# Softmax weights applied by a diagonal matrix in the transposing matmul instead of by tensor_scalar passes

## The chip, the cores and the metric

The kernel runs on one core of a Trainium2 chip. The metric is the device time of one execution in microseconds, the median over several executions. Lower is better.

## The reference

Two layers of a hybrid decoder are computed for a prompt of 1024 tokens and for 8 sample tokens. The part that matters here is the prompt side of the sparse attention (NSA) of layer 0: 8 query heads, 2 key/value heads, head size 64, and three branches with their own keys and values: compressed (cmp), selected (slc) and sliding window (win).

```
def masked_softmax(s, mask):
    ...
    e = jnp.exp(s - m)
    d = jnp.sum(e, axis=-1, keepdims=True)
    return e / jnp.where(d > 0, d, 1.0)
...
o = sum over branches of gate[branch] * einsum('bkgtn,bnkd->btkgd', p[branch], v[branch])
```

So for each token and head, the exponentials of a branch are multiplied by gate / sum of that branch, transposed, and multiplied by the values; the three branches are added.

## The kernel before

One core does all of the work. PE is TensorE, DVE is VectorE, ACT is ScalarE, POOL is GpSimd, SP is SyncE. Each engine has its own instruction stream in a fixed order, and semaphores tie them together. The change lies in the prompt attention. A **unit** is one head (j, half) and one block i of 128 query tokens, with the tokens on the partitions. There are 64 units, i from 7 down to 0, eight for each i. Two units in a row are a **pair**, m = 0 to 31. A pair of block i has b blocks of up to 128 key columns: i+1 of slc, min(i+1, 5) of win and one of cmp (63 columns), so b = 14, 13, 12, 11, 9, 7, 5 and 3 for i = 7 down to 0. They are handled in groups of two.

Stages of a unit n, with their lines:

- PE `first(n)` (L2487, L2488): the scores in f16, a high and a low part, into PSUM banks 0 to 3. Only one unit's scores fit there, so its slc part waits until DVE has read the slc part of the unit before.
- DVE `biased(n)` (L1753): adds the distance table, takes the minimum for the softmax, writes f32 to the slot SS[n % 6]; three pieces, slc, win and cmp.
- ACT `exponential(n)` (L1194): exp in place, three pieces, with the three sums in DG.
- DVE `weighted(n)`: reciprocal of the sums (L1784), times the gates (L1792; for i = 0 L1789 and L1790, where the cmp weight is also multiplied by VALID), signal rg_here. For odd n DVE then multiplies the three pieces of the slot by the three weights (L1798). For even n POOL does this (L892).
- PE `second(m)`: for each group, four transposes (L2537: the slot's 128x128 block is the stationary operand, the f32 identity the moving one) into one of three PSUM banks (4, 5, 7). ACT copies them to f16 (L1218, the high part), DVE makes the rest (`low_part`, L1774), and two groups later PE multiplies both by the values (`values`, L2522 and L2523), into bank 6. It also issues the scores of units 2m+4 and 2m+5 in mid-pair and near the end.
- ACT copies one half of the head outputs (L1203), and DVE adds the other (`heads_sum(m-1)`, L1764) behind the first low part of the next pair. The first value matmul of a pair waits for this.

Order of the work on DVE in a pair: biased(2m+3), weighted(2m+2), low part 0, heads_sum(m-1), low parts; at the middle group biased(2m+4) stands ahead of the low part and weighted(2m+3) behind it. ACT runs exponential(2m+3) ahead of the middle group's copy and exponential(2m+4) at the end. POOL also splits four rows of the other mixer's output into f16 parts (`mix_parts`, L882 and L884) behind units 28, 36, 44 and 52. After the last pair the projection begins (L2177).

Of the kernel before, what the change touches and what calls it, by code (L numbers as in the profile page):

```python
# [21 lines left out]
ALU = mybir.AluOpType  # L22
# [4 lines left out]
P = 128  # L27
# [156 lines left out]
def program(nc, x, wk8, wdn, small, cst, hmask, s_hgrn, wgate, pages, cmp_t, slc_kt, slc_v, win_kt, win_v, state_win,  # L184
            w1, w2, pe_t, csn, bias_w, bias_s, tri, table, table_c, s_ff, w_ff, s_sc, w_sc,
            o_y, o_hgrn_p, o_hgrn_s, o_cmp_p, o_slc_p, o_win_p, o_cmp_s, o_slc_s, o_win_s, o_sc, o_ff):
    with ExitStack() as ctx:
# [3 lines left out]
        def sem(name):  # L191
            return ctx.enter_context(nc.semaphore(name))
# [10 lines left out]
        PS = ctx.enter_context(nc.psum_tensor("PS", [P, 8, 512], F32))  # L203
        ident, mean_d, mean_v, ones = (cs[:, n, :] for n in range(4))

        def reg(at0, *shape):
            n = 1
            for s in shape:
                n *= s
            v = R[:, at0:at0 + n]  # L210
            if len(shape) == 2:
                v = v.rearrange("p (a b) -> p a b", b=shape[1])
            if len(shape) == 3:
                v = v.rearrange("p (a b c) -> p a b c", b=shape[1], c=shape[2])
            return v
# [25 lines left out]
        GT = reg(32408, NC + 1, 3 * HB)  # L241
# [44 lines left out]
        NSL, VALID = CSN[:, 320:328], CSN[:, 328:329]  # L286

        TAB, TABC = reg(15416, T + 640), reg(28096, NC, 64)
        SS = [reg(17080 + n * 1728, 1728) for n in range(4)] + [xf[:, n * 1728:(n + 1) * 1728] for n in range(2)]
        PRODUCT = 1024.0  # L290
        OTHER = reg(26608, 2 * P)
        NG, DG, RG = (reg(26552 + 18 * n, 6, 3) for n in range(3))

        U = [reg(WK + n * (2 * TT + 2), TT + 2) for n in range(2)]
# [93 lines left out]
        vl_here = sem("vl_here")  # L388
        th_here = sem("th_here")
        oth_here = sem("oth_here")  # L390
        pw_pool = sem("pw_pool")
        qh_here = sem("qh_here")
        ql_here = sem("ql_here")
        vw_in = sem("vw_in")
# [22 lines left out]
        rg_here = sem("rg_here")  # L417
        t_full = sem("t_full")
# [4 lines left out]
        ptw_here = sem("ptw_here")  # L423
        ob_here = sem("ob_here")
        rd_here = sem("rd_here")
        pw_here = sem("pw_here")
        up_in = sem("up_in")
        y_here = sem("y_here")
        silu_here = sem("silu_here")
# [130 lines left out]

        units = [(i, j + 2 * two, half) for i in reversed(range(NC)) for two in range(HA // 2) for half in range(2) for j in range(2)]
        SCORES, TURNED = 6, 4

        def by_pool(n):

            return n % 2 == 0

        def weigh_turn(n):

            return sum(by_pool(k) == by_pool(n) for k in range(n))  # L570

        TURN_BANKS = (4, 5, 7)
        group_at = [0]
# [3 lines left out]
        def spans(i):  # L577

            return ((1, slice((NC - 1 - i) * P, T)), (2, slice(T + (4 - min(i, 4)) * P, T + 640)),
                    (0, slice(T + 640, T + 640 + NCP)))  # L580
# [250 lines left out]
        def _(pool):  # L831
# [52 lines left out]
                pool.tensor_tensor(MX[k][:, 1, :], mix[:, k, :], MX[k][:, 0, :], ALU.subtract).then_inc(mix_a, 1)  # L884

            for n in range(len(units)):
                i = units[n][0]
                if by_pool(n):
                    pool.wait_ge(rg_here, n + 1)
                    for c, cols in spans(i):  # L890
                        part = SS[n % SCORES][:, cols]
                        ins = pool.tensor_scalar(part, part, RG[:, n % SCORES, c:c + 1], None, ALU.mult)  # L892
                    ins.then_inc(pw_pool, 1)
                if n in (28, 36, 44, 52):
                    mix_parts((n - 28) // 8)

# [491 lines left out]
        def _(dve):  # L1388
# [388 lines left out]
            def weighted(n):  # L1777

                if n >= len(units):
                    return  # L1780
                i, j, half = units[n]
                rg = RG[:, n % SCORES, :]
                dve.wait_ge(ex_here, n + 1)
                dve.reciprocal(rg, DG[:, n % SCORES, :]).then_inc(rd_here, 1)  # L1784
                dve.wait_ge(rd_here, n + 1)
                h = j + 4 * half
                gate = GT[:, i, 3 * h:3 * h + 3]
                if i == 0:
                    dve.scalar_tensor_tensor(rg[:, 0:1], rg[:, 0:1], VALID, gate[:, 0:1], ALU.mult, ALU.mult)  # L1789
                    dve.tensor_tensor(rg[:, 1:3], rg[:, 1:3], gate[:, 1:3], ALU.mult).then_inc(rg_here, 1)  # L1790
                else:
                    dve.tensor_tensor(rg, rg, gate, ALU.mult).then_inc(rg_here, 1)  # L1792
                if by_pool(n):
                    return
                dve.wait_ge(rg_here, n + 1)
                for c, cols in spans(i):
                    part = SS[n % SCORES][:, cols]
                    ins = dve.tensor_scalar(part, part, rg[:, c:c + 1], None, ALU.mult)  # L1798
                ins.then_inc(pw_here, 1)

            biased(0)
            biased(1)
# [348 lines left out]
        def _(pe):  # L2151
# [352 lines left out]
            def second(m):  # L2504
                i, _, half = units[2 * m]
                bl = blocks(i)

                def values(g):
                    turn = group_at[m] + g
                    pe.wait_ge(t_free, turn + 1)  # L2510
                    if g == 0 and m:
                        pe.wait_ge(pv_free, m)
                    if g == m == 0:
                        pe.wait_ge(vl_here, 6)
                    for b, (kind, t, _) in enumerate(bl[2 * g:2 * g + 2]):
                        high, low = (PT[:, turn % TURNED, n, 2 * b * P:2 * (b + 1) * P] for n in range(2))
                        if kind == "cmp":
                            v, high, low = VPC[0:NCP, half, :], high[0:NCP], low[0:NCP]
                        else:
                            v = VP[:, ("slc", "win").index(kind), t, half, :]  # L2520
                        out = PS[:, 6, 0:2 * P]
                        pe.matmul(out, v, high, start=(g == b == 0), stop=False, skip_group_check=True)  # L2522
                        ins = pe.matmul(out, v, low, start=False, stop=(2 * g + b == len(bl) - 1), skip_group_check=True)  # L2523
                    return ins

                for n in (2 * m, 2 * m + 1):
                    pe.wait_ge(pw_pool if by_pool(n) else pw_here, weigh_turn(n) + 1)
                for g in range(groups[i]):
                    turn = group_at[m] + g
                    if g == groups[i] // 2:  # L2530
                        first(2 * m + 4)
                    if turn >= 3:
                        pe.wait_ge(t_free, turn - 2)
                    for b, (kind, _, c) in enumerate(bl[2 * g:2 * g + 2]):
                        rows_out = NCP if kind == "cmp" else P
                        for k in range(2):
                            ins = pe.transpose(PS[0:rows_out, TURN_BANKS[turn % 3], (2 * b + k) * P:(2 * b + k + 1) * P],  # L2537
                                               SS[(2 * m + k) % SCORES][:, c:c + rows_out], ident)
                    ins.then_inc(t_full, 1)
                    if g >= 2:  # L2540
                        values(g - 2)
                first(2 * m + 5)
                if groups[i] > 1:
                    values(groups[i] - 2)
                values(groups[i] - 1).then_inc(pv_full, 1)
# [293 lines left out]
```

## Time and profile before

| | us |
|---|---|
| median of 3 runs | 2778.16 |
| lowest and highest | 2777.63 and 2779.33 |
| profiled execution, its time | 2780.29 |
| profiled execution, its span | 2778.6 |
| PE, DVE, ACT, POOL busy in the span | 2596.5, 1801.8, 1080.8, 732.0 |

The profile is of one execution. Its mean granted clock of TensorE was 0.975 of full speed. Busy time is a share of the span on each engine; matmuls are pipelined and their ends are modelled, so consecutive records overlap and a run of them is best read from start to start. In a group of instructions the form is out<-in with partitions x elements; idle time stands with what ended it. L-numbers are lines of the kernel before.

### The profile page before, as it was taken

The page shows a single profiled execution, that of the slowest core. Times are in us where ns is not written, and L with a number is a line of the kernel's source. Part 1 is how long each engine was busy: PE and PEld are TensorE (multiplying, and loading weights), DVE is VectorE, ACT ScalarE, POOL GpSimd, SP SyncE. Part 2 cuts the span into 40 slices and gives each one's busy share as a digit, 9 for nine tenths or more (in the row PEclk, how much of TensorE's full clock was granted, in tenths as well). Part 3 has the DMA queues.
Part 4 walks back from the last instruction along what each step waited for, and adds up shares of the span by engine and source line. Part 5 has one row for each costly group of instructions (what it writes and reads, how often), then busy time and mean ns, then how long its engine had stood idle before and what let it go on. Part 6 is the DMA issues. An engine that isn't in the chain of part 4 may idle for free.

```text
span 2778.6 us, 47340 instructions
## 1 busy us (share of the span) xinstructions
PE 2596.5 (93%) x18601; PEld 1858.0 (67%) x18601; DVE 1801.8 (65%) x2588; ACT 1080.8 (39%) x1568; POOL 732.0 (26%) x729
## 2 busy tenths in 40 slices
PE   7888888899787799999999999999999999999996
PEld 4667667655565556677678668666666686687675
DVE  7364665425999845786675778533447676785687
ACT  7464654321777733332332334211123323332332
POOL 1240403313444400333231432011102332332321
PEclk9989999999999889999999999999999999999998
DMA  4222223355000031111111112111111111111112
GB/s 159 69 70 70 66 67 120 99 182 150 1 1 1 1 114 53 49 38 65 53 46 62 46 53 66 54 45 53 54 46 54 42 65 46 53 46 60 54 44 84
DMA packets 118132, 173.73 MB, mean 63 GB/s; under 512 B 17505, under 2 KB 86482, under 8 KB 117586
## 3 DMA queue, kind: packets, MB, share of 16 engines
q1 hardware_dynamic: 97218, 150.90, 16.4%
q0 software_dynamic: 3792, 12.58, 1.4%
q10 hardware_dynamic: 16960, 8.16, 1.0%
q8 instruction: 93, 1.52, 0.2%
q14 instruction: 69, 0.57, 0.1%
HBM read 161.47 MB, written 14.30 MB: 63 GB/s over the span
## 4 chain that ended last, share of the span: by engine, by line
PE 70%; DVE 14%; SPq 5%; issue 5%; ACT 5%; DMA 1%; POOL 1%; DVEq 0%; ACTq 0%; POOLq 0%
PE PS L2177 49%; PE PS L2646 12%; ACT xT L1021 3%; DVE R L1774 2%; PE PS L2224 2%; SPq L673 2%; PE PS L2289 1%; SPq L676 1%; DVE R L1753 1%; SPq L592 1%; SPq L587 1%; PE PS L2522 1%; PE PS L2460 1%; DVE R L2071 1%; DVE W L1927 1%
## 5 line engine op out<-in xcount | busy, mean ns | idle before, releaser
L2177 PE MATMUL PS<-hT,R 128*128 128x344 f16 x9936 | 1460.5, 310 | 20.2 <-DVE R L648 17.7
L2177 PEld LDWEIGHTS PS<-hT,R 128*128 128x128 f16 x9936 | 973.4, 98 | 503.1 <-issue 19.9
L642 ACT ACTIVATE R<-W 128x1024 f16<-128x1024 f32 x158 | 166.4, 1054 | 709.8 <-PE PS L2177 664.7
L2646 PE MATMUL PS<-R 128*128 128x258 f16 x3360 | 372.9, 273 | 2.3 <-DVE xT L1946 2.2
L2646 PEld LDWEIGHTS PS<-R 128*128 128x128 f16 x3360 | 325.8, 97 | 48.8 <-DVE xT L1946 4.0
L648 DVE SCALAR_TENSOR_TENSOR R<-W,R 128x1024 f16<-128x1024 f32 x158 | 228.5, 1447 | 138.6 <-ACT R L642 138.1
L1900 DVE SCALAR_TENSOR_TENSOR R<-R 128x1024 f32<-128x1024 f32 x192 | 265.3, 1382 | 18.2 <-ACT R L1277 12.8
L916 POOL COPY R<-R 128x2 f32<-128x2 f32 x88 | 92.4, 1050 | 624.1 <-DVE R L2071 624.1
L2071 DVE SCALAR_TENSOR_TENSOR R<-PS,R 128x1032 f32<-128x1032 f32 x88 | 108.2, 1229 | 218.8 <-PE PS L2177 218.7
L924 POOL TENSOR_TENSOR R<-R 128x516 f16<-128x516 f32 (+2 forms) x82 | 185.4, 2274 | 231.1 <-ACT R L1288 231.1
L2177 PE MATMUL PS<-R 128*128 128x344 f16 x1368 | 202.6, 311 | 6.6 <-DVE R L2046 2.9
L2177 PEld LDWEIGHTS PS<-R 128*128 128x128 f16 x1368 | 134.3, 98 | 74.5 <-DVE R L2046 3.6
L1288 ACT ACTIVATE R<-R 128x1548 f16<-128x1548 f32 (+2 forms) x88 | 84.9, 991 | 193.7 <-DVE R L2040 127.6
L908 POOL TENSOR_TENSOR xT<-xT,R 128x516 f32<-128x516 f32 x66 | 97.6, 1505 | 220.6 <-ACT R L1297 220.6
L1946 DVE SCALAR_TENSOR_TENSOR xT<-PS,xT 128x516 f32<-128x516 f32 x132 | 91.2, 694 | 93.5 <-PE PS L2646 85.4
L1021 ACT ACTIVATE xT<-xT 64x1024 f32<-64x1024 f32 x64 | 124.9, 1952 | 46.6 <-DMA xT<-cmp_t 42.3
L2522 PE MATMUL PS<-R 128*128 128x256 f16 (+1 forms) x296 | 76.9, 281 | 56.4 <-DVE R L1774 33.4
L1480 DVE SCALAR_TENSOR_TENSOR R<-PS,R 128x1032 f32<-128x1032 f32 x26 | 32.0, 1230 | 130.9 <-PE PS L2177 130.9
L892 POOL TENSOR_SCALAR R<-R 128x63 f32<-128x63 f32 (+8 forms) x66 | 79.9, 1225 | 138.1 <-DVE R L1792 127.8
L1277 ACT ACTIVATE R<-R 128x1032 f32<-128x1032 f32 x88 | 101.6, 1154 | 29.9 <-DVE R L2071 29.9
L1774 DVE SCALAR_TENSOR_TENSOR R<-PS,R 128x512 f16<-128x512 f32 (+1 forms) x160 | 99.3, 644 | 12.6 <-ACT R L1218 11.4
L2003 DVE TENSOR_TENSOR R<-R 128x516 f32<-128x516 f32 x88 | 101.7, 1175 | 2.2
(314 smaller groups left out, 3080.1 us busy)
## 6 DMA issues: line engine op xcount, KB each, us to landing
W<-wk SPq DMA_DIRECT2D x154, 512.0 KB, 3.3
xT<-cmp_t SPq DMA_DIRECT2D x256, 64.0 KB, 1.8
xT<-x SPq DMA_DIRECT2D x16, 516.0 KB, 7.7
W<-wdn SPq DMA_DIRECT2D x16, 512.0 KB, 3.6
W<-wdn SPq DMA_DIRECT2D x16, 384.0 KB, 3.1
W<-wdn SPq DMA_DIRECT2D x16, 320.0 KB, 2.9
o_y<-hT SPq DMA_DIRECT2D x6, 688.0 KB, 3.4
o_win_s<-state_win POOLq DMA_DIRECT2D x1, 4088.0 KB, 23.9
```

The lines of the kernel that those rows point to most:

```text
L642: act.activation(to[:, n, 0, :], W[:, n, :], ACT.Copy, scale=UNIT).then_inc(wh_here, 1)
L648: dve.scalar_tensor_tensor(to[:, n, 1, :], W[:, n, :], UNIT, to[:, n, 0, :], ALU.mult, ALU.subtract).then_inc(w_split, 1)
L924: pool.tensor_tensor(z[:, 1], raw, z[:, 0], ALU.subtract).then_inc(z_here, 1)
L1021: act.activation(XD[64 * i:64 * i + 64, :, g, :], XS[64 * g:64 * g + 64, i], ACT.Copy).then_inc(sides_here, 1)
L1277: act.activation(Y[n], U[n][:, 2:2 + TT], ACT.Copy, scale=FW[:, k, 2:3]).then_inc(ps_free[(u + k) % 2], 1)
L1774: dve.scalar_tensor_tensor(PT[:, turn % TURNED, 1, 0:cols], PS[:, TURN_BANKS[turn % 3], 0:cols], PRODUCT, PT[:, turn % TURNED, 0, 0:cols], ...
L1900: own.up(dve.scalar_tensor_tensor(y[:, 0:T], row[:, r:r + T], weight(r), y[:, 0:T], ALU.mult, ALU.add))
L2003: ins = dve.tensor_tensor(turned(to), turned(one), turned(other), ALU.subtract)
L2071: dve.scalar_tensor_tensor(three(U[n][:, 2:2 + TT]), wide(u + k), 1 / UNIT, three(RS), ALU.mult, ALU.mult).then_inc(u_here, 1)
L2177: ins = pe.matmul(wide(u)[:, m, :], weights[half], src[:, other, m * TW:(m + 1) * TW], start=(first and half == other == 0), stop=(last an ...
L2522: pe.matmul(out, v, high, start=(g == b == 0), stop=False, skip_group_check=True)
L2646: ins = pe.matmul(out[:, m, :], WB[:, n, half, q * P:(q + 1) * P], rows[:, other, m * HW:(m + 1) * HW], start=(n in (0, 1, 4) and q == hal ...
```

## The change

DVE keeps only the reciprocal, and waits, from unit 6 on, until POOL has read the slot's reciprocals of six units ago. POOL multiplies them by the gates into RW (four slots of three), for i = 0 also by VALID, and then multiplies the f32 identity, repeated three times, by the three weights: a row of three 128x128 diagonal matrices, DIAG (four slots). Before that it waits, from unit 4 on, for the transposes of the pair two before. No engine multiplies the slots any more. In `second`, PE waits for both diagonals of the pair, and each transpose becomes a plain f32 matmul with the diagonal of its branch in place of the identity, which transposes and weighs at once. Shown by the lines before and after:

```
@@ -289,6 +289,8 @@
         SS = [reg(17080 + n * 1728, 1728) for n in range(4)] + [xf[:, n * 1728:(n + 1) * 1728] for n in range(2)]
         PRODUCT = 1024.0
         OTHER = reg(26608, 2 * P)
+        DIAG = reg(28880, 4, 3 * P)
+        RW = reg(30416, 4, 3)
         NG, DG, RG = (reg(26552 + 18 * n, 6, 3) for n in range(3))
 
         U = [reg(WK + n * (2 * TT + 2), TT + 2) for n in range(2)]
@@ -388,7 +390,6 @@
         vl_here = sem("vl_here")
         th_here = sem("th_here")
         oth_here = sem("oth_here")
-        pw_pool = sem("pw_pool")
         qh_here = sem("qh_here")
         ql_here = sem("ql_here")
         vw_in = sem("vw_in")
@@ -423,7 +424,8 @@
         ptw_here = sem("ptw_here")
         ob_here = sem("ob_here")
         rd_here = sem("rd_here")
-        pw_here = sem("pw_here")
+        rv_here = sem("rv_here")
+        diag_here = sem("diag_here")
         up_in = sem("up_in")
         y_here = sem("y_here")
         silu_here = sem("silu_here")
@@ -561,14 +563,6 @@
         units = [(i, j + 2 * two, half) for i in reversed(range(NC)) for two in range(HA // 2) for half in range(2) for j in range(2)]
         SCORES, TURNED = 6, 4
 
-        def by_pool(n):
-
-            return n % 2 == 0
-
-        def weigh_turn(n):
-
-            return sum(by_pool(k) == by_pool(n) for k in range(n))
-
         TURN_BANKS = (4, 5, 7)
         group_at = [0]
         for i, _, _ in units[::2]:
@@ -884,13 +878,20 @@
                 pool.tensor_tensor(MX[k][:, 1, :], mix[:, k, :], MX[k][:, 0, :], ALU.subtract).then_inc(mix_a, 1)
 
             for n in range(len(units)):
-                i = units[n][0]
-                if by_pool(n):
-                    pool.wait_ge(rg_here, n + 1)
-                    for c, cols in spans(i):
-                        part = SS[n % SCORES][:, cols]
-                        ins = pool.tensor_scalar(part, part, RG[:, n % SCORES, c:c + 1], None, ALU.mult)
-                    ins.then_inc(pw_pool, 1)
+                if n >= 4:
+                    pool.wait_ge(t_full, group_at[n // 2 - 1])
+                i, j, half = units[n]
+                h = j + 4 * half
+                gate, rg = GT[:, i, 3 * h:3 * h + 3], RW[:, n % 4, :]
+                pool.wait_ge(rd_here, n + 1)
+                pool.tensor_tensor(rg, RG[:, n % SCORES, :], gate, ALU.mult).then_inc(rg_here, 1)
+                pool.wait_ge(rg_here, n + 1)
+                if i == 0:
+                    pool.tensor_scalar(rg[:, 0:1], rg[:, 0:1], VALID, None, ALU.mult).then_inc(rv_here, 1)
+                    pool.wait_ge(rv_here, n - len(units) + 9)
+                pool.tensor_tensor(DIAG[:, n % 4, :].rearrange("p (c q) -> p c q", q=P),
+                                   ident.unsqueeze(1).to_broadcast([P, 3, P]),
+                                   rg.unsqueeze(2).to_broadcast([P, 3, P]), ALU.mult).then_inc(diag_here, 1)
                 if n in (28, 36, 44, 52):
                     mix_parts((n - 28) // 8)
 
@@ -1779,24 +1780,10 @@
                 if n >= len(units):
                     return
                 i, j, half = units[n]
-                rg = RG[:, n % SCORES, :]
+                if n >= SCORES:
+                    dve.wait_ge(rg_here, n - SCORES + 1)
                 dve.wait_ge(ex_here, n + 1)
-                dve.reciprocal(rg, DG[:, n % SCORES, :]).then_inc(rd_here, 1)
-                dve.wait_ge(rd_here, n + 1)
-                h = j + 4 * half
-                gate = GT[:, i, 3 * h:3 * h + 3]
-                if i == 0:
-                    dve.scalar_tensor_tensor(rg[:, 0:1], rg[:, 0:1], VALID, gate[:, 0:1], ALU.mult, ALU.mult)
-                    dve.tensor_tensor(rg[:, 1:3], rg[:, 1:3], gate[:, 1:3], ALU.mult).then_inc(rg_here, 1)
-                else:
-                    dve.tensor_tensor(rg, rg, gate, ALU.mult).then_inc(rg_here, 1)
-                if by_pool(n):
-                    return
-                dve.wait_ge(rg_here, n + 1)
-                for c, cols in spans(i):
-                    part = SS[n % SCORES][:, cols]
-                    ins = dve.tensor_scalar(part, part, rg[:, c:c + 1], None, ALU.mult)
-                ins.then_inc(pw_here, 1)
+                dve.reciprocal(RG[:, n % SCORES, :], DG[:, n % SCORES, :]).then_inc(rd_here, 1)
 
             biased(0)
             biased(1)
@@ -2523,8 +2510,7 @@
                         ins = pe.matmul(out, v, low, start=False, stop=(2 * g + b == len(bl) - 1), skip_group_check=True)
                     return ins
 
-                for n in (2 * m, 2 * m + 1):
-                    pe.wait_ge(pw_pool if by_pool(n) else pw_here, weigh_turn(n) + 1)
+                pe.wait_ge(diag_here, 2 * m + 2)
                 for g in range(groups[i]):
                     turn = group_at[m] + g
                     if g == groups[i] // 2:
@@ -2533,9 +2519,11 @@
                         pe.wait_ge(t_free, turn - 2)
                     for b, (kind, _, c) in enumerate(bl[2 * g:2 * g + 2]):
                         rows_out = NCP if kind == "cmp" else P
+                        branch = ("cmp", "slc", "win").index(kind)
                         for k in range(2):
-                            ins = pe.transpose(PS[0:rows_out, TURN_BANKS[turn % 3], (2 * b + k) * P:(2 * b + k + 1) * P],
-                                               SS[(2 * m + k) % SCORES][:, c:c + rows_out], ident)
+                            ins = pe.matmul(PS[0:rows_out, TURN_BANKS[turn % 3], (2 * b + k) * P:(2 * b + k + 1) * P],
+                                            SS[(2 * m + k) % SCORES][:, c:c + rows_out],
+                                            DIAG[:, (2 * m + k) % 4, branch * P:(branch + 1) * P], start=True, stop=True)
                     ins.then_inc(t_full, 1)
                     if g >= 2:
                         values(g - 2)
```

## Rows read from the trace of the kernel before

**Rows 1.** stretches between head sums: length, busy PE, PEld, DVE, ACT, POOL, PEclk, DMA share, GB/s

```profile
719.03:754.50 35.47, 28.69 (x228) 21.08 (x228) 31.85 (x82) 26.38 (x61) 15.34 (x10) 1.00 0.01 1
754.50:799.46 44.96, 35.54 (x288) 26.54 (x288) 40.30 (x108) 33.42 (x81) 18.87 (x13) 1.00 0.00 1
799.46:838.35 38.89, 33.49 (x272) 24.76 (x272) 37.04 (x104) 31.09 (x77) 17.39 (x13) 1.00 0.01 1
838.35:876.59 38.24, 30.56 (x254) 22.83 (x255) 36.52 (x104) 28.95 (x77) 19.32 (x15) 1.00 0.01 1
876.59:910.37 33.78, 26.96 (x212) 20.28 (x210) 31.65 (x100) 24.75 (x73) 16.91 (x15) 0.95 0.00 1
910.37:938.98 28.61, 21.26 (x177) 15.78 (x174) 26.06 (x96) 20.89 (x70) 14.23 (x16) 0.94 0.01 2
938.98:963.45 24.47, 15.74 (x130) 10.93 (x130) 21.38 (x96) 16.85 (x67) 11.67 (x16) 0.93 0.00 1
963.45:981.30 17.85, 12.71 (x60) 6.74 (x60) 11.16 (x60) 9.32 (x39) 3.64 (x7) 0.51 0.47 182
```

**Rows 2.** who waited for whom, 698 to 982 us: total us, times, longest

```profile
PEld PS L2522 <- DVE R L1774: 70.3, 68, 3.4
```

**Rows 3.** timeline, VectorE, three head sums in a row: start us, us

```profile
847.56 0.41 DVE L1764 SCALAR_TENSOR_TENSOR R<-PS,R 64x256 f32<-64x256 f32 x1
...
858.98 0.43 DVE L1764 SCALAR_TENSOR_TENSOR R<-PS,R 64x256 f32<-64x256 f32 x1
...
867.81 0.41 DVE L1764 SCALAR_TENSOR_TENSOR R<-PS,R 64x256 f32<-64x256 f32 x1
```

**Rows 4.** timeline, 887 to 892 us, VectorE, GpSimd and TensorE

```profile
887.22 1.04 POOL L882 CAST R<-R 128x1032 f16<-128x1032 f32 x1
...
887.35 0.93 DVE L1792 TENSOR_TENSOR R<-R 128x3 f32<-128x3 f32 x1
...
888.32 2.45 DVE L1798 TENSOR_SCALAR R<-R 128x512 f32<-128x512 f32 x1
...
888.35 2.14 POOL L884 TENSOR_TENSOR R<-R 128x1032 f16<-128x1032 f32 x1
...
891.98 0.28 PE L2522 MATMUL PS<-R 128*128 128x256 f16 x1 [3.15 <-DVE R L1774]
```

**Rows 5.** groups of instructions by line, VectorE, 693 to 982 us: busy us, mean ns

```profile
L1798 DVE TENSOR_SCALAR R<-R 128x63 f32<-128x63 f32 (+8 forms) x66 | 28.3, 485 | 0.8
...
L1798 DVE TENSOR_SCALAR xT<-xT,R 128x63 f32<-128x63 f32 (+8 forms) x30 | 14.6, 543 | 0.4
...
L1792 DVE TENSOR_TENSOR R<-R 128x3 f32<-128x3 f32 x56 | 10.4, 186 | 1.9
```

**Rows 6.** timeline, TensorE, runs of f32 matmuls: an earlier stage, then the transposes

```profile
104.50 1.73 PE L2289 MATMUL PS<-R 128*128 128x128 f32 x14
106.06 0.27 PE L2291 MATMUL PS<-cs,R 128*128 128x128 f32 x1
...
845.52 1.47 PE L2537 MATMUL PS<-cs,R 128*128 128x128 f32 x12
```

**Rows 7.** timeline, TensorE, two value matmuls in a row

```profile
841.19 0.27 PE L2522 MATMUL PS<-R 128*128 128x256 f16 x1
...
841.30 0.27 PE L2523 MATMUL PS<-R 128*128 128x256 f16 x1
```

**Rows 8.** timeline, start of a pair of i=4

```profile
845.79 0.82 DVE L1753 CUSTOM_DVE_ANT_0 xT<-PS,R 128x640 f32<-128x640 f32 x1
...
848.11 0.27 PE L2522 MATMUL PS<-R 128*128 128x256 f16 x1 [1.12 <-DVE R L1764]
```

**Rows 9.** groups of instructions by line and shape, GpSimd, whole run

```profile
L917 POOL COPY R<-R 128x8 f32<-128x8 f32 x88 | 20.2, 229 | 0.0
...
L892 POOL TENSOR_SCALAR R<-R 128x384 f32<-128x384 f32 x4 | 4.9, 1242 | 8.1 <-DVE R L1792 8.1
```

**Rows 10.** timeline, GpSimd, the first weighing

```profile
699.87 5.57 POOL L892 TENSOR_SCALAR R<-R 128x1024 f32<-128x1024 f32 x3 [42.49 <-DVE R L1792]
```

## The prediction, made before the changed kernel had run

> **What bounds the kernel now.** I read the busy time by stretch first. The change touches only the prompt attention, from about 700 to 981 us of a span of 2778.6 us, so everything else keeps its time. Each stretch in [rows 1] runs from one head sum (L1764) to another and holds the pairs of one token block i: three pairs for i=7 in the first, four in each other one, and the last has three periods of i=0 and the tail. Divided by four they give the period of a pair: 11.8 us for i=7 (35.47/3), 11.2, 9.7, 9.6, 8.4, 7.2 and 6.1 us down to i=1, some 5.1 us for i=0. VectorE is busy for 90% of the time down to i=2 (36.52 of 38.24 us for i=4); TensorE's busy time is lower, and it includes the tails of matmuls that overlap. Then the waits: TensorE's largest wait is for the low part that VectorE makes, 70.3 us in 68 waits [rows 2]. So VectorE's queue sets the pace here, and TensorE has slack.
>
> Third, the periods are not all alike. One of four in each of i=4, 3, 2 and 1 is long: 11.42 us between the first two head sums of [rows 3], 8.83 us between the next two. The timeline names the cause for i=3: VectorE's tensor_scalar over 512 columns takes 2.45 us and the 128x3 multiply before it 0.93 us while GpSimd runs the conversion of mix rows (L882, L884), and TensorE then waits 3.15 us for a low part [rows 4]. Against the three other pairs of each block, these four cost 2.5, 3.8, 2.9 and 2.8 us: 12.0 us in all (each stretch of [rows 1] less four times the mean of its three short periods, 8.94, 7.50, 6.42 and 5.42 us).
>
> **Removed from VectorE.** The 96 tensor_scalars of the odd units go (28.3 + 14.6 us), and so do the gate multiplies, 10.4 us for 56 [rows 5]. Some 56 us leave the engine that sets the pace. The four collisions go with them: what GpSimd's two-input instruction held up was exactly L1798 and L1792, and both are gone. VectorE keeps the score pass, the low parts, the head sums and a reciprocal per unit. Per pair of b blocks of 128 columns that is about 0.57b + 1.3 us, 9.2 us for i=7 (b=14): it stops being the bound.
>
> **Added to TensorE, the term that decides.** A transpose becomes a real f32 matmul. The 12 transposes of the second line of [rows 6] go out one per 0.109 us ((1.47-0.27)/11). The f32 matmuls of L2289, also 128x128 weights by 128 columns, leave 14 records from 104.50 to 106.06 us, 0.111 us each; the code issues seven there, so a real f32 matmul is two records and 0.223 us. Transposes are 592 in all (2 x 4 x 74 blocks). 592 x (0.223-0.111) = 66 us more for TensorE. The Trainium skill speaks against this edit more strongly: "TensorE: Matmul & The Clock Gate" (Terms) makes transpose mode four times faster for FP32, and "FP8 and Floating Point Precision" (TensorE Precision Notes) gives true FP32 four passes; by four times today's pace the sum would be some 200 us instead of 66. The trace shows two times, and the row is this very shape, so I take 66.
>
> Whether those 66 us show depends on the pair. A value matmul takes 0.109 us for 256 columns [rows 7], and scores run at the same rate, twice over (b-1)x128+63 columns for each of two units. TensorE's own work per pair is then 0.66b - 0.1 us before and 0.88b - 0.1 us after: 12.2 us for i=7, 11.3, 10.4, 9.5, 7.8, 6.0, 4.3 and 2.5 us down to i=0 (b = 14, 13, 12, 11, 9, 7, 5, 3). From i=7 to i=3 that alone is above the present short period (11.8, 11.2, 9.7, 8.9, 7.5 us). TensorE becomes the bound, and what it still waits comes on top. At a pair's start three groups are transposed, then the first value matmul waits for the low part and the head sum: 1.12 us now [rows 8]. The extra 12 x 0.112 = 1.3 us of transposes cover that, but the delay on the other side remains: the score pass of a unit (1.7 us at i=4 from its pieces of 0.82 us, 2.1 at i=7), reciprocal 0.2, low part 0.6 and head sum 0.4 make 2.9 to 3.4 us from the last low part, and the exponential on ScalarE ends at about the same place and delays the first copy; TensorE has 3.0 to 3.2 us of work there. Bounds are 0 and today's 1.12 us; I take 0.4 to 0.9, mean 0.6. After: 12.9, 12.2, 10.8, 10.1 and 8.25 us, so +1.1, +1.0, +1.1, +1.1 and +0.75 a pair, times four, **+20 us**.
>
> **Added to GpSimd, and the new wait.** It loses the tensor_scalars of the even units and gets 64 gate multiplies and 64 diagonals, 128x384 with both inputs in SBUF. The trace has no such instruction with repeated operands. Its neighbours: 2.14 us for a two-input 1032 columns [rows 4], which scales to 0.8 plus a start-up of 0.1 to 0.4; one-input 384 columns with a pointer scalar 1.24 us, and 0.23 us for 8 columns [rows 9]. The diagonal is 0.9 to 1.3 us, I take 1.0, nearest to the two-input row; the small multiply 0.2 to 0.46, I take 0.25; semaphores 0.25. So 1.5 us from reciprocal to diagonal (1.2 to 2.0), 3 us a pair: below every period. It is off the path for i=7 to 3, where the second unit's reciprocal comes in mid-pair. In short pairs a loop closes: first transposes 0.9 (now doubled), ScalarE copy 0.7, low part 0.7, head sum 0.4, score pass of the next unit, another low part, reciprocal 0.2, GpSimd 1.5, and the next pair's first transpose. For i=2 this sums to 7.0 us, for i=1 to 6.0 us, against 6.4 and 5.4 now: +0.6 each. At i=0 the granted clock is 0.51 [rows 1], so the doubled first group costs 1.8 instead of 1.1 us and the loop is about 6.6 us against 5.3, less if the clock is up: +4.5 us with the tail. Together **+9.5 us**. The mix-row conversion (1.04 + 2.14 us, [rows 4]) stands in GpSimd's queue between the diagonals of units 28 and 29, 36 and 37, and so on: covered for i=4 and 3, late by 0.7 and 1.7 us for i=2 and 1: **+2.4 us**. The added wait on t_full for a free slot (two pairs back) and VectorE's on rg_here (six units back) are long satisfied: nothing, unless GpSimd fell a whole pair behind.
>
> **Start.** Now the first weighing takes 5.57 us on GpSimd [rows 10] and the first transpose starts at 705.5. After, unit 1's exponential (ends 701.6), reciprocal and 1.5 us of GpSimd give 703.5: **-2 us**.
>
> **Sum.** +20 + 9.5 + 2.4 - 12 - 2 = +18 us, rounded down to +17 for overlap between the terms. The profiled execution took 2780.3 us (span 2778.6), the median is 2778.2, 2 us lower: 2797 us on the profiled one, **2795 us** for the median. No DMA moves; the reload of x hangs on the last pairs and has slack before the next norm.
>
> **Rivals.**
> 1. *TensorE absorbs it* (chance 0.20). If the residual wait at pair start is 0 and GpSimd needs 1.1 us, the long pairs cost only +8 us and the short ones +4, against -14: about 2777 us, not slower. It decides where the first value matmul stands: if the low part is ready when the third group of transposes ends, this holds. For it: TensorE idles 1.12 us there today. Against: ScalarE and VectorE chains are as long as TensorE's doubled work. A warmer clock would add to it: TensorE's idle times of the collisions (3.15 us in [rows 4]) fall in the three stretches with a granted clock of 0.93 to 0.95, and the last one is granted 0.51 [rows 1], 1.2 of 2.4 GHz for nearly all of it; full clock at i=0 is worth some 3 us.
> 2. *GpSimd is late* (0.15). With 2.0 us or more per unit the loops of i=2 to 0 gain another 0.5 us or more each, and the mix rows push a diagonal out by 2 us in four pairs: 2803 to 2812 us.
> 3. *The f32 matmul keeps the transpose's pace* (0.03). Then VectorE's relief is paid out: periods fall to about 9.5 us for i=7, total near 2745 us. The two records per matmul speak against it.
> 4. *The four-times rule of the skill* (0.02): some 130 us slower. L2289 speaks against it.
>
> My forecast has 0.60.
>
> **How the numbers follow.** 0.2% is 5.6 us, about what a measurement can tell. Faster: 0.03 from rival 3, 0.08 from rival 1's lower half. Same: 0.12 from rival 1 and 0.02 from the forecast's lower edge. Slower: the rest, 0.75. The range takes the forecast with its bounds (wait 0 to 1.1, GpSimd 1.2 to 2.0: +4 to +30), most of rival 1 and rival 2: 2775 to 2810.
>
> **What would show it.** The matmuls of the changed line should be about 1184 records at 0.111 us; TensorE waits for L1774 should fall from 100 us to some 30; the head sums of i=7 should lie 12.9 us apart, of i=4 10.1 us apart and without an 11 us one; L1798-like stretching should be gone; GpSimd's diagonal should be near 1.0 us, and the first transpose near 703.5 us. I am wrong if the i=7 period stays under 12.2 us (then the records are cheaper), or if the periods of i=2 and 1 shrink (then the GpSimd loop doesn't close).

## Result and profile after

| | before | after |
|---|---|---|
| median, us | 2778.7 | 2797.4 |
| lowest and highest, us | 2777.6 to 2779.8 | 2796.3 to 2805.4 |
| profiled execution, its time and span | 2780.3, 2778.6 | 2805.4, 2803.7 |
| attention stage in it, first reciprocal to last head sum | 699.3 to 981.3: 282.0 | 708.0 to 1005.5: 297.5 |
| span behind that stage | 1797.3 | 1798.2 |

The ratio after to before is 1.0073, 95% interval 1.0054 to 1.0092: slower by 0.7%. The profiled execution of after is its slowest one. Its attention stage starts 8.7 us later than before's, in work that the change doesn't touch; over the profiles of this study the first reciprocal stands anywhere from 697.5 to 708.0 us. So below the stage's own length is compared: 297.5 against 282.0 us, +15.5 us. It repeats far better than the whole: the periods of i=7 to 4 came out within 0.02 us in three kernels that share the changed TensorE stream.

The first view is the busy time by stretch again, with the columns of [rows 1]; each stretch goes from head sum to head sum (L1765 now) and holds the same pairs.

```profile
727.18:765.59 38.41, 38.41 (x316) 31.48 (x315) 28.17 (x67) 27.08 (x61) 6.15 (x12) 1.00 0.00 1
765.59:813.37 47.78, 47.78 (x395) 39.24 (x394) 35.74 (x88) 34.35 (x81) 8.20 (x16) 1.00 0.01 1
813.37:857.64 44.27, 44.27 (x371) 36.35 (x370) 32.59 (x84) 31.96 (x77) 8.20 (x16) 1.00 0.00 1
857.64:897.95 40.31, 40.31 (x337) 32.74 (x336) 30.05 (x84) 29.95 (x77) 11.35 (x18) 1.00 0.01 2
897.95:931.28 33.33, 33.33 (x283) 27.77 (x282) 25.07 (x81) 25.39 (x73) 11.35 (x18) 1.00 0.01 1
931.28:959.57 28.29, 27.36 (x239) 22.27 (x237) 19.69 (x77) 21.77 (x71) 11.34 (x18) 1.00 0.00 1
959.57:983.26 23.69, 20.25 (x172) 14.69 (x170) 14.50 (x73) 16.86 (x67) 12.12 (x21) 1.00 0.01 1
983.26:1005.50 22.24, 17.03 (x78) 10.15 (x78) 8.01 (x41) 9.54 (x39) 6.45 (x15) 0.64 0.51 186
```

TensorE's records leave no gap down to i=3 (38.41 of 38.41 us), VectorE has fallen from 90% to 73% for i=7 and 75% for i=6. The bound has changed engines. The three stretches with a clock of 0.93 to 0.95 in [rows 1] are at 1.00 now.

The waits of the stage after (columns of [rows 2], 700 to 1008 us) say the same from the other side:

```profile
DVE R L1775 <- ACT R L1219: 80.3, 99, 4.3
ACT R L1219 <- PE PS L2524: 79.8, 139, 2.8
...
PEld PS L2524 <- POOL R L892: 9.5, 12, 1.5
...
PEld PS L2509 <- DVE R L1775: 3.1, 7, 1.1
```

TensorE's wait for low parts was 70.3 us [rows 2] and is 3.1 us. All seven of these waits stand behind 930 us, in the short pairs. Now ScalarE waits for TensorE, and VectorE for ScalarE, 80 us each. New is a wait of TensorE for GpSimd's diagonal (L892 of this kernel), 12 times, 11 of them behind 930 us.

Groups of instructions (the columns of [rows 5]) show the added work. The first row, from the page, and the second are the real f32 matmuls, by the slots that they read; all but the first come from the view by shape, 690 to 1020 us:

```profile
L2524 PE MATMUL PS<-R 128*128 128x128 f32 (+1 forms) x812 | 115.6, 286 | 4.3 <-POOL R L892 4.1
...
L2524 PE MATMUL PS<-R,xT 128*128 128x128 f32 x332 | 47.5, 286 | 1.8 <-POOL R L892 1.8
...
L892 POOL TENSOR_TENSOR R<-cs,R 128x384 f32<-128x384 f32 x64 | 53.1, 829 | 5.0
...
L887 POOL TENSOR_TENSOR R<-R 128x3 f32<-128x3 f32 x64 | 12.6, 196 | 247.1 <-DVE R L1786 246.8
```

The line has 1184 records (812, and 372 on the slots in xT, of which the 332 full ones are shown; the other 40 are of the 63-column block), two for each of 592 products. A diagonal takes 0.83 us and the gate multiply 0.20 us.

Third, TensorE's timeline in a pair of i=7, first the three groups at its start, then one group in the middle, with the value matmuls behind each; the last line is VectorE's head sum in the same pair:

```profile
737.58 3.17 PE L2524 MATMUL PS<-R,xT 128*128 128x128 f32 x24
740.73 0.27 PE L2509 MATMUL PS<-R 128*128 128x256 f16 x1
740.84 0.27 PE L2510 MATMUL PS<-R 128*128 128x256 f16 x1
741.04 0.28 PE L2509 MATMUL PS<-R 63*128 63x256 f16 x1
...
744.14 1.06 PE L2524 MATMUL PS<-R,xT 128*128 128x128 f32 x8
745.03 0.27 PE L2509 MATMUL PS<-R 128*128 128x256 f16 x1
...
740.15 0.43 DVE L1765 SCALAR_TENSOR_TENSOR R<-PS,R 64x256 f32<-64x256 f32 x1
```

Eight records take 0.89 us from start to start, 0.111 each, as the stage of [rows 6] did. The wait of 1.12 us in front of the first value matmul [rows 8] is almost gone. In the pairs of i=7 to i=4 this matmul still starts 0.147 us behind the end of the head sum, as it does in the kernel before, so the head sum still releases it; but the last product's record has started only 0.12 or 0.26 us ahead of it, by turns, where it was 1.2 to 1.5 us before. A wait of 0.01 to 0.15 us is left. In the pairs of i=3 and i=2 the head sum is over 0.6 to 1.1 us before the value matmul starts, which follows the products at their own pace, without a wait.

The start of the stage is GpSimd's chain and TensorE's first product (two answers of the timeline):

```profile
708.36 0.19 POOL L887 TENSOR_TENSOR R<-R 128x3 f32<-128x3 f32 x1 [42.41 <-DVE R L1786]
708.63 0.83 POOL L892 TENSOR_TENSOR R<-cs,R 128x384 f32<-128x384 f32 x1
710.59 0.20 POOL L887 TENSOR_TENSOR R<-R 128x3 f32<-128x3 f32 x1 [1.13 <-DVE R L1786]
710.87 0.83 POOL L892 TENSOR_TENSOR R<-cs,R 128x384 f32<-128x384 f32 x1
...
711.75 3.27 PE L2524 MATMUL PS<-R 128*128 128x128 f32 x24 [0.67 <-POOL R L892]
```

GpSimd needs 1.10 us from 708.36 to 709.46, against 5.57 us for the first weighing in [rows 10]. From the first reciprocal to the first transpose it is 3.7 us (708.0 to 711.75) instead of 6.2 us.

### The profile page after: what moved, and what is told of

The parts are those of the page before. It is cut to its first block, busy times and chain, and to the rows that moved or that the text cites. A ratio compares the mean times of both kernels' runs of the same rounds, so it can differ in the third digit from the quotient of the medians.

```text
span 2803.7 us, 48513 instructions
## 1 busy us (share of the span) xinstructions
PE 2675.6 (95%) x19193; PEld 1934.0 (69%) x19193; DVE 1758.0 (63%) x2420; ACT 1085.8 (39%) x1568; POOL 687.4 (25%) x769
## 4 chain that ended last, share of the span: by engine, by line
PE 76%; DVE 8%; ACT 5%; SPq 5%; issue 4%; POOL 1%; DMA 1%; DVEq 0%; ACTq 0%; POOLq 0%
PE PS L2164 49%; PE PS L2634 12%; PE PS L2524 5%; ACT xT L1022 3%; PE PS L2211 2%; PE PS L2276 1%; SPq L667 1%; SPq L670 1%; PE PS L2509 1%; SPq L586 1%; SPq L581 1%; PE PS L2510 1%; PE PS L2474 1%; PE PS L2475 1%; PE PS L2447 1%
## 5 line engine op out<-in xcount | busy, mean ns | idle before, releaser
L1219 ACT ACTIVATE R<-PS 128x512 f16<-128x512 f32 (+1 forms) x160 | 89.7, 563 | 80.0 <-PE PS L2524 79.8
L2524 PE MATMUL PS<-R 128*128 128x128 f32 (+1 forms) x812 | 115.6, 286 | 4.3 <-POOL R L892 4.1
L2524 PEld LDWEIGHTS PS<-R 128*128 128x128 f32 (+1 forms) x812 | 99.2, 188 | 14.7 <-POOL R L892 6.8
```

The source lines that it names most:

```text
L2524: ins = pe.matmul(PS[0:rows_out, TURN_BANKS[turn % 3], (2 * b + k) * P:(2 * b + k + 1) * P], SS[(2 * m + k) % SCORES][:, c:c + rows_out], ...
```

## Experiments

The kernels of the first three experiments were executed once each, and the first two of them leave the softmax weights out of the computation. The periods of a pair, in us, from the starts of the head sums, are the measure in all of them; the sum over the pairs of each block stands here (three of i=7, four of the others, for i=0 three and the tail), with the length of the stage.

| kernel | i=7 | 6 | 5 | 4 | 3 | 2 | 1 | 0 | stage |
|---|---|---|---|---|---|---|---|---|---|
| before | 35.47 | 44.96 | 38.89 | 38.24 | 33.78 | 28.61 | 24.47 | 17.85 | 282.0 |
| after | 38.41 | 47.78 | 44.27 | 40.31 | 33.33 | 28.29 | 23.69 | 22.24 | 297.5 |
| e1_transpose | 31.52 | 39.27 | 36.56 | 33.55 | 27.28 | 24.06 | 21.45 | 19.08 | 248.8 |
| e2_no_diag | 38.41 | 47.78 | 44.27 | 40.32 | 33.32 | 26.30 | 20.24 | 16.08 | 285.0 |
| e3_twice | 38.41 | 47.78 | 44.27 | 40.31 | 33.44 | 31.89 | 29.65 | 25.22 | 311.0 |
| e4_before_early | 35.46 | 44.96 | 38.87 | 36.10 | 29.95 | 25.51 | 23.10 | 17.85 | 278.7 |
| e5_half | 34.87 | 43.50 | 40.45 | 36.94 | 29.25 | 26.19 | 22.65 | 20.98 | 284.3 |
| e6_three_early | 35.47 | 44.95 | 38.88 | 36.11 | 29.94 | 25.53 | 23.15 | 19.48 | 273.2 |
| e7_best | 34.87 | 43.92 | 38.87 | 35.88 | 29.55 | 25.54 | 23.09 | 19.49 | 272.9 |

The first two rows are the kernels of the case; the e-numbers are the experiments below, in order; the stage also holds the stretch from the first reciprocal to the first head sum, 19.7 us before and 19.1 us after.

### The second record of the f32 matmul alone

```
-   ins = pe.matmul(..., SS[...][:, c:c + rows_out], DIAG[:, (2 * m + k) % 4, ...], start=True, stop=True)
+   ins = pe.transpose(..., SS[...][:, c:c + rows_out], ident)
```

> The changed kernel with its diagonals, waits and GpSimd work kept, but PE again transposes by the identity (the softmax weights are left out of the computation). Theory (the real f32 matmul's second record is what makes the long pairs 12.8 us): the 592 transposes go back to one record of 0.11 us, the i=7 pairs fall from 12.8 to about 10 us, those of i=4 from 10.1 to about 8.2, i=1 from 5.9 to 5.5, and the time falls by some 45 us to about 2750. Rival (GpSimd's new chain or the waits pace the long pairs): i=7 stays above 12 us and the time above 2785.

It took 2746.1 us in one execution, the kernel before beside it 2775.0. The stage falls by 48.7 us against after, and i=7 from 12.8 to 10.5 us a pair; the theory named 45 us and 10 us. Every other part of the change was in place, so the real product with its second record is what costs. It costs in the short pairs too: i=2, 1 and 0 give back 4.2, 2.2 and 3.2 us against after. The waits over the stage show whose turn it is then:

```profile
PEld PS L2509 <- DVE R L1775: 35.8, 40, 1.9
...
PE PS L2509 <- DVE R L1765: 24.6, 28, 1.5
```

Here VectorE's low parts and head sums hold TensorE again, as in [rows 2], at half the amount. This is also the gain that the edit would have if weighing were free in the matmul: 33 us off the stage of before, the 12 us of the collisions among them.

### The wait for the diagonal alone

```
-   pe.wait_ge(diag_here, 2 * m + 2)
+   pe.wait_ge(rd_here, 2 * m + 2)
...
-   DIAG[:, (2 * m + k) % 4, branch * P:(branch + 1) * P], start=True, stop=True)
+   ident, start=True, stop=True)
```

> The changed kernel with the real f32 matmul, but against the identity and without a wait for the diagonals, which GpSimd still builds (the softmax weights are left out). Theory (GpSimd's 1.2 us between reciprocal and matmul closes a loop in short pairs only): i=7 to i=3 keep 12.8 to 8.3 us, i=2 falls from 7.1 to about 6.5, i=1 from 5.9 to 5.1, i=0 from 6.5 to 5.7, in all 7 to 9 us less, about 2789. Rival (PE's doubled first group alone makes the short pairs longer, GpSimd is beside it): all periods stay, 2797.

2784.1 us. (This kernel's VectorE also waits for the last diagonal behind its last head sum, which is outside the measured stage.) The sums of i=7 to i=3 are those of after to 0.01 us: GpSimd has no part in them, and it makes no difference there whether the moving operand is the diagonal or the identity. i=2, 1 and 0 give back 2.0, 3.5 and 6.2 us, and the stage 12.5 us. That is more than the 7 to 9 us expected; i=0 fell furthest. Part of that is the clock, which the stretch of i=0 shows as 0.89 where after has 0.64:

```profile
968.84:984.92 16.08, 11.87 (x78) 7.80 (x78) 7.90 (x40) 9.49 (x39) 6.43 (x15) 0.89 0.45 156
```

How much of the 6.2 us is the diagonal's and how much the clock's stays open, and whether the shorter loop is what kept the clock up; the 5.5 us of i=2 and 1 were all at a clock of 1.00 in both.

### GpSimd's chain made longer

```
+   pool.tensor_tensor(DIAG..., ident..., rg..., ALU.mult).then_inc(dd_here, 1)
+   pool.wait_ge(dd_here, n + 1)
    pool.tensor_tensor(DIAG..., ident..., rg..., ALU.mult).then_inc(diag_here, 1)
```

> The changed kernel with each diagonal built twice on GpSimd, one after the other, some 0.93 us more per unit. Theory: no change for i=7 to i=3, and about +0.9 us in each of the pairs of i=2, 1 and 0 (12 pairs), together +9 to +11 us, about 2807. Rival (GpSimd has slack in the short pairs too): under +3 us. Rival (GpSimd is near the pace everywhere): all pairs longer, +25 us or more.

2814.8 us, stage +13.5 us. i=7 to i=3 stand still to 0.1 us, i=2 is longer by 0.90 us a pair, the whole of the second diagonal. The four pairs of i=1 are longer by 1.28, 1.91, 0.90 and 1.88 us. The third one ran at a full granted clock; the three others overlap with half-clock stretches, which after doesn't have there, and all that goes beyond 0.9 us falls in these three. The windows of the second and the third:

```profile
967.21:975.06 7.85, 6.45 (x54) 5.34 (x54) 3.93 (x20) 4.57 (x17) 5.80 (x7) 0.92 0.01 4
975.06:981.66 6.60, 4.89 (x43) 3.54 (x42) 3.37 (x18) 4.01 (x18) 3.95 (x7) 1.00 0.00 1
```

The mix rows are not the cause of that: they end at 969.38 us, and GpSimd then stands idle for 0.93 us until VectorE's reciprocal comes.

```profile
967.24 2.14 POOL L879 TENSOR_TENSOR R<-R 128x1032 f16<-128x1032 f32 x1
970.32 0.19 POOL L888 TENSOR_TENSOR R<-R 128x3 f32<-128x3 f32 x1 [0.93 <-DVE R L1791]
```

In the stretch from 930 to 1010 us, TensorE's waits for the diagonal grew from 8.7 us (weight loads) and 5.2 us (matmuls) in after to these (L897 is the diagonal, L2529 the product):

```profile
PEld PS L2529 <- POOL R L897: 17.6, 11, 2.1
PE PS L2529 <- POOL R L897: 13.9, 11, 1.8
```

So added GpSimd time enters the short pairs one for one where the clock is the same, and the long ones not at all. Removed time doesn't: the run before took 1.4 us of GpSimd's out of the path and got back 0.5 us a pair at i=2 and 0.9 at i=1. Something else is close behind it there, and the run with the single record, which gives back 1.1 and 0.6 us, shows that TensorE's doubled products are part of it.

### The collisions, taken out of the kernel before

```
+   pool.wait_ge(vl_here, 6)
+   for k in range(HA):
+       mix_parts(k)
    for n in range(len(units)):
...
-       if n in (28, 36, 44, 52):
-           mix_parts((n - 28) // 8)
```

> The kernel before with the four mix-row conversions moved from behind units 28, 36, 44 and 52 to ahead of GpSimd's unit loop, where GpSimd waits for 42 us. Theory (GpSimd's conversion holds up VectorE's L1798 and L1792, and this is worth 12.0 us to any kernel that loses the meeting): the four long pairs of 11.4, 11.3, 9.4 and 8.2 us disappear, the first weighing starts up to 2 us later, in all 10 to 12 us less, about 2768. Rival (those pairs are long for another cause): four long pairs stay and the time stays at 2778 or gets longer by 2 us.

2777.1 us against 2782.4 beside it; the ratio to before is 0.9975 (0.9966 to 0.9985), about half of the 10 to 12 us expected. All four long pairs are gone: 11.42, 11.28, 9.37 and 8.20 us became 9.29, 7.63, 6.53 and 5.57. The sums of i=4, 3 and 2 fall by 2.1, 3.8 and 3.1 us, as the theory says. That of i=1 falls by only 1.4 us, since its first and last pair are each 0.6 us longer, both with a half-clock stretch (940.6 to 944.0 us and from 957.7 us on).

Another way in which the place of the conversion could matter is GpSimd's own queue, where the next weighing stands behind it. The trace of the kernel before speaks against that: after the conversion of [rows 4] GpSimd is idle for 3.52 us before its next weighing.

```profile
888.35 2.14 POOL L884 TENSOR_TENSOR R<-R 128x1032 f16<-128x1032 f32 x1
894.00 3.11 POOL L892 TENSOR_SCALAR R<-R 128x512 f32<-128x512 f32 x2 [3.52 <-DVE R L1792]
```

The start was misjudged: GpSimd's timeline shows the conversions beginning at 693.5 us, since they stood behind its wait for the last sample bank, and they delay the first weighing to 707.1 us.

```profile
693.54 1.04 POOL L882 CAST R<-R 128x1032 f16<-128x1032 f32 x1 [35.76 <-PE PS L2468]
694.67 2.14 POOL L884 TENSOR_TENSOR R<-R 128x1032 f16<-128x1032 f32 x1
...
704.67 2.46 POOL L884 TENSOR_TENSOR R<-R 128x1032 f16<-128x1032 f32 x1
707.11 10.49 POOL L895 TENSOR_SCALAR R<-R 128x1024 f32<-128x1024 f32 x6
```

From first reciprocal to first head sum it is 26.9 us instead of 19.7: 7.1 us lost, 2 expected.

### Half of the change

```
+   if n % 2 == 0:
+       for c, cols in spans(i): ... pool.tensor_scalar(part, part, rg[:, c:c + 1], None, ALU.mult)
+       continue
...
+   if k == 0:
+       pe.transpose(out, part, ident)
+   else:
+       ins = pe.matmul(out, part, DIAG[...], start=True, stop=True)
```

(against after, with the mix rows as in the run before it)

> Half of the change: odd units by diagonal and real f32 matmul, even units weighed by GpSimd's tensor_scalars and transposed by the identity; the mix rows converted ahead of the loop as in the run beside it. Theory: PE gets 33 us more instead of 66 and VectorE loses all of its weighing, so i=7 falls from 11.8 to about 11.3 us and i=6 from 11.2 to 10.4, i=5 to 3 stay within 0.2 us of the short periods of before (9.7, 8.9, 7.5), i=2, 1 and 0 gain 0.1 to 0.7 us; with the 12 us of the collisions about 2765. Rival (PE is the bound with 33 us more as well): i=7 at 12 us or more and the time no better than the run beside it.

2784.5 us, ratio to before 1.0011 (1.0000 to 1.0022): no gain. Against the run before it, which has the same mix rows, i=7 and i=6 are 0.2 and 0.4 us a pair shorter, less than forecast; i=5 and i=4 longer by 0.4 and 0.2, i=0 by 3.1 us in all. The start, from first reciprocal to first head sum, takes 29.5 us against 26.9 there and 19.7 in the kernel before. The forecast of 2765 missed by 19 us, about half of it at the start.

### Two versions meant to be fast

```
+   pool.wait_ge(vl_here, 6)
+   for k in range(HA - 1):
+       mix_parts(k)
    wait_full(pool, U_S + 7)
    ... the unit loop, without mix rows ...
+   mix_parts(HA - 1)
```

> The kernel before with three of the mix-row conversions where GpSimd is idle, from 689 us on (ahead of its wait for the last sample bank, which stood in front of them in the earlier run and cost 7.1 us at the start), and the fourth behind the last unit. Theory: the start is back at 19.7 us from the first reciprocal to the first head sum, the long pairs of i=4, 3, 2 and 1 are gone (-2.1, -3.8, -3.1, -2.8), and the fourth conversion may meet the last weighing on VectorE (up to +2): the attention stage 271 to 273 us against 282.0, the time 9 to 11 us below the kernel before. Rival (the start is held by the conversion itself, not by where it waits): the stage stays near 279 us.

2771.6 us against 2780.8 beside it, ratio 0.9969 (0.9957 to 0.9980): 9 us or 0.3% faster, and so faster than both kernels of the case. The stage is 273.2 us, the start 19.7 us as before. The conversions begin at 687.1 us and end in time:

```profile
687.12 1.04 POOL L880 CAST R<-R 128x1032 f16<-128x1032 f32 x1 [31.51 <-DVE R L1730]
...
694.90 2.15 POOL L882 TENSOR_TENSOR R<-R 128x1032 f16<-128x1032 f32 x1
698.11 5.58 POOL L895 TENSOR_SCALAR R<-R 128x1024 f32<-128x1024 f32 x3 [1.05 <-DVE R L1794]
```

The fourth, now at the end, still costs 1.6 us at i=0: VectorE's multiply of one column (L1791), 0.22 us in the other units, takes 1.85 us under it.

```profile
963.05 1.85 DVE L1791 SCALAR_TENSOR_TENSOR R<-R,HM 128x1 f32<-128x1 f32 x1
...
962.75 2.14 POOL L882 TENSOR_TENSOR R<-R 128x1032 f16<-128x1032 f32 x1
```

And i=1 again gives 1.3 us instead of 2.8: its first and last pair are 6.20 and 5.98 us where they were 5.57 and 5.35, and the windows of the first pair, the next and the last show why.

```profile
928.40:934.60 6.20, 4.93 (x34) 3.74 (x35) 4.99 (x24) 4.35 (x17) 2.79 (x5) 0.74 0.00 0
934.60:940.20 5.60, 4.14 (x38) 2.95 (x36) 5.03 (x24) 4.48 (x18) 1.72 (x3) 0.99 0.00 0
...
945.31:951.29 5.98, 4.17 (x28) 2.84 (x28) 4.63 (x26) 4.02 (x19) 2.15 (x5) 0.76 0.00 1
```

The granted clock was 0.74 in the first and 0.76 in the last, half speed (1.2 of 2.4 GHz) for about 3 us of each; with 0.99 the second pair took 5.60 us.

The last run adds, for the odd units of i=7, 6 and 3 only, the diagonal on GpSimd and the real matmul on PE, and leaves their weighing out of VectorE's queue:

```
+   HALF = (7, 6, 3)
-   if by_pool(n):
+   if by_pool(n) or i in HALF:
        return
```

> The run beside it, and in addition the odd units of i=7, 6 and 3 by diagonal and real f32 matmul, where the half-way run had shorter pairs (34.9, 43.5 and 29.2 us against 35.5, 45.0 and 30.0), all other units as before. Theory (a half dose pays only where VectorE, not PE, ends up as the bound): another 2 to 3 us less, the stage 268 to 271 us, the time 11 to 14 us below the kernel before. Rival (the gains of the half-way run came with its neighbours, for instance from GpSimd doing the gates): nothing more than the run beside it.

Ratio 0.9971 (0.9960 to 0.9982), median 2771.6 us: the same as the run beside it, where 2 to 3 us less were forecast. The pairs got shorter as in the half-way run (i=7 by 0.6 us, i=6 by 1.0, i=3 by 0.4, in their sums), but the start takes 1.9 us longer. The first odd diagonal stands behind the first weighing in GpSimd's queue; that accounts for 0.45 us up to the first transpose. The other 1.5 us come behind it, where this run has a half-clock stretch of 3.4 us (706.1 to 709.5 us) and the run beside it has none. How much of them is the clock's was not tested.

```profile
698.52 5.15 POOL L906 TENSOR_SCALAR R<-R 128x1024 f32<-128x1024 f32 x3 [1.06 <-DVE R L1813]
703.65 0.82 POOL L912 TENSOR_TENSOR R<-cs,R 128x384 f32<-128x384 f32 x1
```

Leaving the first pair out of it was not tried.

## Why the prediction was right, point by point

The forecast was 2795 us, +17; measured were 2797.4 us, +18.6 by the medians and +15.5 in the stage of the two profiles. The 3.1 us between the two lie outside the stage, and no run explains them. By its own steps:

- **TensorE's added work**, 66 us by two records of 0.111 us each: right. 1184 records at 0.111 us, and the bound moved to TensorE for i=7 to i=3. Undoing this alone takes 48.7 us off. Rivals 3 and 4 fall with it. The Trainium skill calls transpose mode four times faster for FP32 ("TensorE: Matmul & The Clock Gate", Terms); the traces don't agree: 128x128 in 0.109 us as a transpose [rows 6] and in 0.223 us as a product, a factor of two.
- **Long pairs, +20 us**: right in size, +19.0 us (204.1 us for i=7 to i=3, against 185.1 at the short periods of before, three pairs counted for i=7). The reason given for its last part failed: the prediction put 0.4 to 0.9 us a pair into a wait ahead of the first value matmul, and expected TensorE's waits for low parts to fall to some 30 us. They fell to 3.1 us, and the wait ahead of the first value matmul to 0.01 to 0.15 us. That the size came out is luck: what stands in its place is a longer stream. In the pair shown, 24 records take 3.15 us instead of 2.7 in the first three groups; 0.33 us of the difference lie at the 63-column block of cmp, where four records start 0.16 to 0.21 us behind the one before instead of 0.11 (its transposes went at 0.109 each in [rows 6]), and 0.14 us is the wait. Behind them stand 0.20 us instead of 0.11 on either side of the 63-row value matmuls, which the count left out. i=7 has 12.8 us of stream where column counts gave 12.2.
- **VectorE's relief and the collisions, -12 us**: right. No pair of after stands out. Moving the mix rows in the kernel before shows them as the cause of all four long pairs. The sums of i=4, 3 and 2 fall by 9.1 us; for i=1 it is 1.3 to 1.4 us instead of 2.8, since half-clock stretches lengthen two other pairs there. GpSimd's two-input instruction is not alone in it, as the prediction had it: the 0.93 us multiply of [rows 4] ran under the one-input conversion.
- **GpSimd**, 1.5 us a unit (bounds 1.2 to 2.0): 1.1 us on the engine (0.19, a gap, 0.83), 1.4 us from the start of the reciprocal to the diagonal's end. The loop in short pairs, +9.5 us: +9.0 us against the short periods (2.6 for i=2, 2.0 for i=1, 4.4 for i=0). One kernel that takes the diagonal out of the loop and one that lengthens it show that GpSimd is in it. It is not GpSimd's alone: taking out the wait for the diagonal gives back 11.6 us (6.2 of them at i=0, in part the clock's), going back to single-record transposes gives back 9.6 us, so either undoes it. The prediction has both in its loop. But the terms that it lists for i=2 come to about 6.3 us (score pass 1.2), not 7.0, so that 7.0 met the measured 7.07 is partly luck. Its sign that the periods of i=2 and 1 must not shrink holds for the short ones (6.42 to 7.07 and 5.42 to 5.92 us); the sums of four shrank, since they lost their long pair. Rival 2 falls.
- **Mix rows in GpSimd's queue, +2.4 us**: wrong, it is about 0. At i=2 the conversion follows diagonal 44 at 937.3 us and ends at 940.5 us, and the next reciprocal starts at 941.4 us. The even unit's reciprocal comes sooner in the pair than I had it, so the gap behind it is long enough; at i=1 there are 0.28 us to spare. Not even with GpSimd's longer chain did it come true.
- **Start, -2 us**: -2.5 us to the first transpose; 0.6 us of it are left at the first head sum, since the first pair is longer as well.

The parts add up: 19.0 + 9.0 - 12.0 - 0.6 = 15.4 us, measured 15.5. That the total was met within 2.4 us is partly luck: the mix rows were 2.4 us too high, the start 1.4 us too low, 1 us was taken off for overlap that no row shows, and the medians are 3 us further apart than the stages. Rival 1, that TensorE absorbs the extra work, falls: for it the wait had to vanish and nothing come in its place. The wait did all but vanish, but the stream itself was longer than its column counts.

## What to carry to other kernels

Folding a scale into a transpose by a diagonal makes it a true f32 product, and here that took twice the time of the transpose: count both engines before moving work, per stage and per pair, since TensorE can have slack by the waits and still not enough for this. When an engine is relieved, look for what its remaining work collides with first: 9 us lay in the place of four small conversions on GpSimd. A helper engine that is idle for three quarters of the stage can still close a loop where the periods are short; lengthening and removing its step tells that in two runs. Removing it tells what is gained only down to the next path behind it.

## What had not been expected of the hardware

- A two-input GpSimd instruction with both inputs repeated (128x384 f32, stride 0 in one dimension each) took 0.83 us, little more than its share by columns of the 2.14 us for 1032 (0.80 us).
- VectorE's 128x3 multiply took 0.93 us while GpSimd ran a one-input conversion from f32 to f16 [rows 4], so the collision is not limited to GpSimd's two-input instruction. Nor does it need many columns on VectorE: one column took 1.85 us instead of 0.22.
- Where the stalls were taken out of the kernel before, half-clock stretches stood in other places and took part of the gain: 0.6 us each in two pairs of 5.4 and 5.6 us.
- With a 128x63 block as the stationary operand, the f32 products' records started 0.16 to 0.21 us behind the one before; the transposes of the same block went at 0.109 us.
